# One stage for the final norm and the stores of y, by groups of tiles

## The edit

Norm and stores become one stage, `stage_end`, without a barrier between them. The tokens are taken in three groups of whole tiles: 384, 384 and 288 columns. Each chunk's squares have a place of their own (24 in all). Group 0 has no additions on VectorE: the matmul with ones runs over all 8 chunks and adds them in PSUM. In groups 1 and 2 VectorE adds pairs of chunks, and four matmuls add the pairs. The order on each engine interleaves the groups: VectorE scales group g between the pair additions of group g+1, TensorE turns tile 0 between the sums of groups 1 and 2, and the other tiles after. ScalarE makes all squares and all nine copies out of PSUM; each tile has a store buffer of its own (`m.y_rows`). Transposes still use two places in PSUM in turn.

```diff
--- before.py
+++ after.py
@@ -171,6 +171,8 @@
     m.rstd, e = at(r1, TOK)
     m.sq, e = at(e, SQUARES, PIECE)
     ring0 = e
+    m.y_squares, e = at(r1 + TOK, 3 * KC, 3 * P)
+    m.y_rows, _ = at(e, NT + 1, D_MODEL)
     qix0 = r1
@@ -2008,45 +2010,110 @@
             over_chunks(pool, ends)
-def stage_store_y(nc, m, a):
...
+def stage_end(nc, m, a, gain0):
+    groups = [(0, 3 * P), (3 * P, 3 * P), (6 * P, 2 * P + DEC_SEQ)]
+    names = ["squared", "paired", "summed", "stepped", "ready", "scaled", "turned", "kept", "y_out"]
+    with phase(nc, *names) as s, nc.Block() as block:
+        def square(g, c):
+            return m.y_squares[:, g * KC + c, 0:groups[g][1]]
+        def cols(g):
+            return slice(groups[g][0], groups[g][0] + groups[g][1])
         @block.sync
         def _(sp):
             for i, c0, n in TILES:
...
+                sp.wait_ge(s.kept, i + 1)
                 dst = a["y_prompt"][0, c0:c0 + n, :] if i < NT else a["y_sample"][0]
...
+                sp.dma_start(dst, m.y_rows[0:n, i, :]).then_inc(s.y_out, 16)
+            sp.wait_ge(s.y_out, 16 * (NT + 1))
         @block.tensor
         def _(pe):
...
+            def sum_squares(g, step):
+                out = bank(m, g)[:, 0:groups[g][1]]
+                for c in range(0, KC, step):
+                    if step == 1:
+                        pe.wait_ge(s.squared, g * KC + c + 1)
+                    else:
+                        pe.wait_ge(s.paired, (g - 1) * (KC // 2) + c // 2 + 1)
+                    ins = nc.tensor.matmul(out, m.ones[:, :], square(g, c), start=c == 0, stop=c == KC - step)
+                ins.then_inc(s.summed, 1)
+            def turn(i, c0, n):
                 if i >= 2:
...
+                    pe.wait_ge(s.kept, i - 1)
                 for c in range(KC):
...
+                    pe.wait_ge(s.scaled, i // 3 * KC + c + 1)
+                    o = (2 + i % 2) * 2 * BANK + c * P
                     ins = nc.tensor.transpose(m.ps[0:n, o:o + P], m.hT[:, c, c0:c0 + n], m.ident)
                 ins.then_inc(s.turned, 1)
...
+            sum_squares(0, 1)
+            sum_squares(1, 2)
+            turn(*TILES[0])
+            sum_squares(2, 2)
+            for tile in TILES[1:]:
+                turn(*tile)
         @block.scalar
         def _(act):
...
+            act.preload_act_table_set("natural_log_exp_and_others")
+            own = Chain(act, s.stepped)
+            def squares(g, *chunks):
+                for c in chunks:
+                    nc.scalar.activation(square(g, c), m.xT[:, c, cols(g)], ACT.Square).then_inc(s.squared, 1)
+            def rstd(g):
+                v = m.rstd[:, cols(g)]
+                act.wait_ge(s.summed, g + 1)
+                own(nc.scalar.activation(v, bank(m, g)[:, 0:groups[g][1]], ACT.Ln, bias=m.c[:, C_EPS:C_EPS + 1], scale=1.0 / D_MODEL))
+                nc.scalar.activation(v, v, ACT.Exp, scale=-0.5).then_inc(s.ready, 1)
+            def keep(i, c0, n):
+                act.wait_ge(s.turned, i + 1)
+                nc.scalar.copy(m.y_rows[0:n, i, :], bank(m, (2 + i % 2) * 2, 2)[0:n, :]).then_inc(s.kept, 1)
+            squares(0, *range(KC))
+            squares(1, 0, 1, 2, 3)
+            rstd(0)
+            squares(1, 4, 5, 6, 7)
+            squares(2, 0, 1, 2, 3)
+            rstd(1)
+            squares(2, 4, 5, 6, 7)
+            keep(*TILES[0])
+            rstd(2)
+            for tile in TILES[1:]:
+                keep(*tile)
         @block.vector
         def _(dve):
...
+            def pair(g, k):
+                dve.wait_ge(s.squared, g * KC + 2 * k + 2)
+                nc.vector.tensor_tensor(square(g, 2 * k), square(g, 2 * k), square(g, 2 * k + 1), ALU.add).then_inc(s.paired, 1)
+            def scale(g, *chunks):
+                dve.wait_ge(s.ready, g + 1)
+                for c in chunks:
+                    nc.vector.scalar_tensor_tensor(out=m.hT[:, c, cols(g)], in0=m.xT[:, c, cols(g)],
+                                                   scalar=m.parB[:, gain0 + c:gain0 + c + 1], in1=m.rstd[:, cols(g)],
+                                                   op0=ALU.mult, op1=ALU.mult).then_inc(s.scaled, 1)
+            for g in range(2):
+                pair(g + 1, 0)
+                pair(g + 1, 1)
+                scale(g, 0, 1, 2, 3)
+                pair(g + 1, 2)
+                scale(g, 4, 5)
+                pair(g + 1, 3)
+                scale(g, 6, 7)
+            scale(2, *range(KC))
 def build(nc, a):
@@ -2091,8 +2158,7 @@
         stage_attend(nc, m, a, d, l, load_group)
         stage_norm(nc, m, 2 * FC + KC, load_gate_up(m, a, l, 0), split=True, product_of=("fx", "sb"))
         stage_feed_forward(nc, m, a, l, (a["p_ffn_conv"][l, 0], a["s_ffn_conv"][l, 0]))
-    stage_norm(nc, m, 2 * FC + 2 * KC)
-    stage_store_y(nc, m, a)
+    stage_end(nc, m, a, 2 * FC + 2 * KC)
 # ---- launch ----
```

More of the change, by code:

```diff
@@ L2008, in _ @@
             over_chunks(pool, ends)
-def stage_store_y(nc, m, a):
-    with phase(nc, "turned", "kept_act", "kept_dve", "y_out0", "y_out1") as s, nc.Block() as block:
-        y_out = [s.y_out0, s.y_out1]
+def stage_end(nc, m, a, gain0):
[6 more added lines that the diff above has]
+            return slice(groups[g][0], groups[g][0] + groups[g][1])
         @block.sync
@@ L2018, in _ @@
             for i, c0, n in TILES:
-                sp.wait_ge(s.kept_dve if i % 2 else s.kept_act, i // 2 + 1)
+                sp.wait_ge(s.kept, i + 1)
                 dst = a["y_prompt"][0, c0:c0 + n, :] if i < NT else a["y_sample"][0]
-                sp.dma_start(dst, m.load[0:n, i % 2, :]).then_inc(y_out[i % 2], 16)
-            sp.wait_ge(s.y_out0, 16 * 5)
-            sp.wait_ge(s.y_out1, 16 * 4)
+                sp.dma_start(dst, m.y_rows[0:n, i, :]).then_inc(s.y_out, 16)
+            sp.wait_ge(s.y_out, 16 * (NT + 1))
@@ L2025, in _ @@
         @block.tensor
         def _(pe):
-            for i, c0, n in TILES:
+            def sum_squares(g, step):
[7 more added lines that the diff above has]
+                ins.then_inc(s.summed, 1)
@@ L2028, in _ @@
+            def turn(i, c0, n):
                 if i >= 2:
-                    pe.wait_ge(s.kept_dve if i % 2 else s.kept_act, i // 2)
+                    pe.wait_ge(s.kept, i - 1)
                 for c in range(KC):
-                    o = (i % 2) * 2 * BANK + c * P
+                    pe.wait_ge(s.scaled, i // 3 * KC + c + 1)
+                    o = (2 + i % 2) * 2 * BANK + c * P
                     ins = nc.tensor.transpose(m.ps[0:n, o:o + P], m.hT[:, c, c0:c0 + n], m.ident)
                 ins.then_inc(s.turned, 1)
[L2035 to L2041, removed]
+            sum_squares(0, 1)
@@ L2043, in _ @@
+            sum_squares(1, 2)
[3 more added lines that the diff above has]
+                turn(*tile)
         @block.scalar
         def _(act):
-            keep(act, nc.scalar.copy, 0, s.kept_act)
+            act.preload_act_table_set("natural_log_exp_and_others")
[3 more added lines that the diff above has]
+                    nc.scalar.activation(square(g, c), m.xT[:, c, cols(g)], ACT.Square).then_inc(s.squared, 1)
@@ L2047, in _ @@
+            squares(0, *range(KC))
[9 more added lines that the diff above has]
+                keep(*tile)
         @block.vector
         def _(dve):
-            keep(dve, nc.vector.tensor_copy, 1, s.kept_dve)
+            def pair(g, k):
+                dve.wait_ge(s.squared, g * KC + 2 * k + 2)
+                nc.vector.tensor_tensor(square(g, 2 * k), square(g, 2 * k), square(g, 2 * k + 1), ALU.add).then_inc(s.paired, 1)
```

## What the kernel has to compute

```python
def rmsnorm(x, g, eps=RMS_EPS):
    xf = x.astype(jnp.float32)
    y = xf * lax.rsqrt(jnp.mean(xf * xf, axis=-1, keepdims=True) + eps)
    return (y * g.astype(jnp.float32)).astype(x.dtype)
...
    for l in range(DEPTH):
...
        xp, rp = trunk_layer(xp, empty_past, lw, lam_init, t5_table)
...
        xs, rs = trunk_layer(xs, s_past, lw, lam_init, t5_table)
...
    y_prompt = rmsnorm(xp, g_final)
    y_sample = rmsnorm(xs, g_final)
```

## Baseline

| what | before |
|---|---|
| median of three runs | 3615.29 us |
| the profiled execution: its time / its span in the profile | 3614.62 us / 3612.8 us |
| TensorE / VectorE / ScalarE busy, share of the span | 93% / 66% / 31% |
| last stretch of the span, from ScalarE's table load of the norm on | from 3559.78 us |
| first transpose of the stores / issue of the last store | 3589.98 us / 3609.92 us |

### Profiler output for the unedited kernel

One profiled execution on the slowest core, in us unless ns is written; L12 is line 12 of the kernel. 1 busy time (PEld: TensorE's weight loads), 2 busy tenths in 40 slices (PEclk: granted clock), 3 DMA queues, 4 the chain that ended last, 5 costly groups with the idle time before them and its releaser, 6 DMA issues. The chain is left out here.

```text
span 3612.8 us, 58689 instructions
## 1 busy us (share of the span) xinstructions
PE 3354.2 (93%) x21837; PEld 2922.9 (81%) x21837; DVE 2388.4 (66%) x5038; ACT 1131.4 (31%) x2355; POOL 188.6 (5%) x264
## 2 busy tenths in 40 slices
PE   8988999899879999999898999998996999999995
PEld 6877876566579999999788788655664999999994
DVE  4889975757455665666568899566575566656656
ACT  4322235556321211112132322455463212111112
POOL 1212100000000000000022111000000000000000
PEclk9998999989989999999999999998998999999997
DMA  2221251010011111111012222411000111111101
GB/s 96 80 77 60 80 188 56 27 52 22 12 53 47 52 35 52 45 42 41 20 50 83 81 79 86 154 64 32 28 29 29 46 42 52 35 52 51 36 30 49
DMA packets 227920, 202.92 MB, mean 56 GB/s; under 512 B 25207, under 2 KB 213143, under 8 KB 226439
## 3 DMA queue, kind: packets, MB, share of 16 engines
q1 hardware_dynamic: 227718, 200.27, 17.5%
HBM read 155.15 MB, written 40.72 MB: 54 GB/s over the span
## 5 line engine op out<-in xcount | busy, mean ns | idle before, releaser
L1823 PE MATMUL psum<-h_split,gate_up_split 128*128 128x352 f32 x6336 | 1021.3, 322 | 43.8 <-DVE gate_up_split L1937 43.8
L1823 PEld LDWEIGHTS psum<-h_split,gate_up_split 128*128 128x128 f32 x6336 | 1013.3, 188 | 47.9 <-issue 46.3
L1967 DVE TENSOR_TENSOR arena<-arena,psum 128x352 f32<-128x352 f32 x1056 | 513.7, 521 | 316.3 <-PE psum L1823 316.3
L1823 PE MATMUL psum<-hid_split,down_split 128*128 128x352 f32 x3168 | 523.6, 325 | 11.1 <-DVE down_split L1937 11.1
L1823 PEld LDWEIGHTS psum<-hid_split,down_split 128*128 128x128 f32 x3168 | 517.2, 190 | 11.6 <-issue 11.6
L862 PE MATMUL psum<-w_in_split,h_split 128*128 128x256 f32 x3456 | 418.9, 281 | 1.5 <-ACT arena L993 1.5
L862 PEld LDWEIGHTS psum<-w_in_split,h_split 128*128 128x128 f32 x3456 | 405.9, 190 | 9.4 <-issue 7.4
L1134 DVE TENSOR_SCALAR_CACHE_REDUCE flags<-arena,selection 128x512 uint8<-128x512 f32 (+5 forms) x384 | 363.4, 946 | 13.7
L1694 DVE CUSTOM_DVE_ANT_0 arena<-psum,arena 128x128 f32<-128x128 f32 (+8 forms) x288 | 198.1, 704 | 167.5 <-PE psum L1462 52.9
L1908 ACT CAST hid_split<-hidden 128x1056 fp32r<-128x1056 f32 x44 | 47.4, 1076 | 832.1 <-DVE hidden L1952 832.1
L864 PEld LDWEIGHTS psum<-h_split,w_in_split 128*128 128x128 f32 x1728 | 281.5, 191 | 9.6 <-issue 9.4
(11 more groups left out here) (174 smaller groups left out, 3037.6 us busy)
## 6 DMA issues: line engine op xcount, KB each, us to landing
w_in_raw<-in_w_in SPq DMA_DIRECT2D x24, 1024.0 KB, 5.3
gate_up_raw<-in_w_gate SPq DMA_DIRECT2D x44, 512.0 KB, 3.8
gate_up_raw<-in_w_up SPq DMA_DIRECT2D x44, 512.0 KB, 4.8
down_raw<-in_w_down SPq DMA_DIRECT2D x44, 512.0 KB, 3.2
arena<-k_turned SPq DMA_DIRECT2D x8, 1184.0 KB, 5.6
k_turned<-arena SPq DMA_DIRECT2D x72, 128.0 KB, 2.1
q_turned<-arena SPq DMA_DIRECT2D x48, 176.0 KB, 1.9
arena<-bias_row SPq DMA_DIRECT2D x4, 2048.0 KB, 11.6
```

What stands on the lines that cost most here:

```text
L1823: ins = nc.tensor.matmul(out, w[i], x[k], start=(first and n == 0), stop=(last and n == 2))
L1967: nc.vector.tensor_tensor(x, x, bank(m, down_bank[p])[:, 0:PIECE], ALU.add).then_inc(s.added, 1)
```

## Timing with the edit

Change in run time: -0.41%.

| what | before | after |
|---|---|---|
| median | 3615.22 us (six runs, 3609.85 to 3617.45) | 3600.99 us (six runs, 3596.53 to 3603.87) |
| the profiled execution: time / span | 3614.62 / 3612.8 us | 3603.07 / 3601.0 us |
| table load of the final norm | 3559.78 us | 3563.12 us |
| from that table load to the end of the span ("the stage") | 53.02 us | 37.88 us |

The ratio of after to before is 0.9959, with a 95% interval of 0.9949 to 0.9970: 14.8 us less (0.0041 of 3615), between 10.8 and 18.4. The stage alone lost 15.1 us. Everything ahead of it is the same code, and yet the profiled execution of after came to its table load 3.3 us later; so the two parts of the span have to be read apart.

A forecast was written before the change was run, and what follows sets the result against it. The prediction took two chains, the norm in pieces and stores waiting for buffers, to bound the last 53 us. Sums to 3584.9, tiles to 3595.5, last copy 3596.5, span end 3599.5, plus 2.5, gave 3602 us (3595 to 3607, 8 in 10).

The forecast's parts named there:

- Two of its terms: Last stage: the path up to the last copy, to 3596.5, and from there to the end of the span, about 3599.5.
- The removed running sum: Final norm: the change removes the running sum and adds matmuls and ScalarE copies; no separate size given.
- group 0's sum: Start of the final norm: eight matmuls, 1.68 us each at half clock, later ones at full clock; about 10 us, to 3571.
- Its sum as a whole: Final norm: table loaded at 3561.1, group 0's sum to 3571, then roots, scaling and sums, group 2's ending at 3584.9.
- three tiles at a cold pace: Late tiles on TensorE: the first three of eight take 1.5 to 2.0 us each, the rest 1.1, to 3595.5.
- the end behind the last copy: Final stores: last copy 3596.5, landing 3598.7, end of span about 3599.5; stores follow the copies within 3 us.
- The rival forecast: Last stage: TensorE at half clock throughout, stores draining at 184 GB/s for 20.7 us; 3616 us. Slower had chance 0.03.
- From the span to the time: Whole kernel: time stands 2.5 us above the span, so a span of about 3599.5 gives 3602 us.

## Review

### Why the prediction was right

The forecast was 3602 us, faster, with 3595 to 3607 as its range; measured were 3600.99 us and a ratio of 0.9959 (0.9949 to 0.9970). The direction, the size and the place were right: all of the gain is in the last stage. Two of its terms were off by 2 to 4 us with opposite signs: up to the last copy the stage was 3.9 us quicker than forecast, behind it 2.1 us slower. What is left is a stage of 37.9 us where 39.7 were forecast, so a part of the closeness is luck.

**The main cause.** From the table load of the final norm to the end of the span the kernel took 53.0 us before and 37.9 us after. The 15.1 us between them come apart as 4.3, 3.9 and 7.0. The largest single part, 7.0, is that tiles are turned, copied and stored while later tokens are still being normed: with that overlap taken out of the changed kernel, every transpose held until all tokens are scaled, the stage took 44.8 us, 7.0 more. About 2.2 of these are an estimate for the cold clock at which the transposes then began (four tiles in 6.66 us, where 1.11 each is the pace with the overlap). The next is that a copy no longer waits for a landing: with two store buffers put back in the changed kernel the stage took 42.9 us, 5.0 more, and nine buffers alone in the old kernel brought it from 53.0 to 48.7, 4.3 less. From that kernel to the one without overlap another 3.9 us go. Of these, 2.1 lie ahead of the first transpose (30.2 against 28.1 us from the table load): the last scaling ends 1.4 us sooner, as less is left to scale behind the last root, and from it to the first transpose 0.1 us pass instead of 0.8, as no barrier stands between them. From the first transpose to the end of the last copy both took about 13 us, though all copies had moved to ScalarE; the other 1.8 lie between the last copy and the end (5.6 against 3.8). What shortened that end stays open: no run took the new sums, the barrier and the move of the copies apart.

**The removed running sum was no gain.** The prediction listed VectorE's running sum among what the change removes. The last reciprocal root, which ScalarE starts when the last group's squares are summed, began 23.1 us behind the table load before and 23.5 after. Group 0's sum by eight matmuls takes 8.4 us of the new chain: for its first 5.9 us (to 3570.9) the clock was 0.50, and 0.94 to 1.00 behind that. So the first root began 10.3 us behind the table load instead of 8.2, and that eats what the shorter additions on VectorE save: from the first root to the last 13.1 us passed instead of 15.0. The prediction reckoned about 10 us for group 0's sum, from the end of the table load; it took 9.0. It had scaled a matmul at half clock to 1.68 us from a lone one of 1.54; in a run of them one follows the other every 1.28 us at that clock (two weight loads, 0.64 us apart). Its sum as a whole came to the last matmul of group 2 at 25.1 us behind the table load (3584.9 - 3559.8); measured 23.4.

**The step that failed on the good side: three tiles at a cold pace.** The prediction let the first three of the late tiles take 1.5 to 2.0 us each on TensorE. In the changed kernel tile 0's transposes and the sum of group 2 run shortly before, the clock is 0.94 from 3580.5 to 3586.5 and 1.00 then; tiles 1 and 2 took 1.91 us together, and the later ones in the chain 1.11 each. From the last matmul of the sums to the end of the last copy 9.4 us passed where 11.6 were forecast. Together with the sums, 1.7 us sooner than forecast, the last copy ended 32.8 us behind the table load (3595.94 - 3563.12) instead of the 36.7 forecast (3596.5 - 3559.8). In the kernel whose transposes all wait for the last scaling the cold pace came as forecast: 0.55 of the clock, four tiles in 6.7 us.

**The step that failed on the bad side: the end behind the last copy.** Forecast were 3.0 us from the last copy to the end of the span; it took 5.1. Quicker copies hand the transfers over faster than they can leave: in the 1.6 us around the last copy and on to 2.3 us behind it the DMA engines were full and moved 422 GB/s. A tile of 512 KB needs 1.2 us at that rate, ScalarE delivers one every 1.1 us, and the last small store queued behind the big ones: it took 4.2 us to land, where before the change it took 2.1. So 2 of the 3.9 us gained on the copies went into a queue. The other kernels bear this out: with copies that wait for landings the end behind the last copy took 2.8 to 2.9 us, with nine buffers 3.8 to 5.6.

The Trainium skill, page "DMA: Bandwidth & Descriptors", section "Where 436 GB/s comes from", puts the ceiling of the SBUF ports at 435 GB/s, and the trace's 422 agrees with it. For transfers between HBM and SBUF that section has about 358 GB/s on the HBM side as the limit; these stores moved more, and the measurement decides.

**The rival forecast**, 3616 us, was a stage at half clock throughout whose stores drain at 184 GB/s. Neither happened: full clock for the late tiles, 422 GB/s at the end.

**From the span to the time.** The prediction put the time 2.5 us above the span. That is the median of several runs less the span of one execution; in the profiled executions themselves the time stood 1.8 us above the span before and 2.1 after.

### What to carry to other kernels

When a last stage is a chain of norm, turn, copy and store, first let finished columns flow on while others are still worked on; here that was worth 7.0 us of 15.1 (the clock that it keeps up included), and deeper store buffers another 4.3 to 5.0. Add up what each engine hands on and compare it with the transfers' rate: here a copy of 512 KB came every 1.1 us and needed 1.2 us to leave, so quicker engines alone should gain little more at the end; no run here tried that. For a change of 0.4% read the changed stage in the trace, from a marker ahead of it to the end, beside the time of the whole.

### What was not expected of the hardware

- The way to the stage varies more than most of its parts are worth: with the same code ahead of it, the table load stood at 3556.75, 3557.76, 3559.17, 3559.78 and 3563.12 us in five profiled executions. So the kernel with two store buffers, whose stage is 5.0 us longer, came to its stage 6.4 us sooner in the profiled executions and ended sooner; that the like also brought its median of 3601.7 us so close to 3600.99 is likely, but not shown.
- Transposes alone brought TensorE's clock up: in the changed kernel with every transpose held until the last scaling, nothing but transposes ran on TensorE from 3585.83 on, with 4.63 us of standing still ahead of them, and the granted clock went from 0.55 to 1.00, that is to 2.4 GHz. The Trainium skill, page "TensorE: Matmul & The Clock Gate", section "Part 4: PE-mode transpose", says that the full clock does not engage for TensorE's transpose mode; for these float32 transposes the measurement differs, and it decides.
- The removal of waits left the end to the transfers in every kernel with nine buffers: 379 to 382 GB/s over the last 6 to 7 us of copies in two of them, 422 GB/s over the 1.6 us around the last copy in the third.
